# A streaming encoder layer: the sample's value block and output turn over all 128 rows of the array instead of 64

**Trace summary.** The page is one execution under the profiler, slowest core; times in us unless marked ns, Lnnn a source line. Parts: engine busy times, 40 slices in busy tenths (PEclk is TensorE's granted clock), DMA queues, the critical chain, the costliest instruction groups (busy, mean ns, idle before and its releaser), DMA issues.

```text
span 1171.8 us, 22786 instructions
## 1 busy us (share of the span) xinstructions
PE 1141.7 (97%) x8318; PEld 1085.8 (93%) x8318; DVE 482.7 (41%) x908; ACT 426.5 (36%) x905; POOL 504.0 (43%) x420
## 2 busy tenths in 40 slices
PE   6999999999999999999999899999999999999897
PEld 5888988888888889999999899999999999999897
DVE  3433344555554662112442367214313511442655
ACT  6344444444445444232223353212222221233352
POOL 4533334344543533333445554544434443444641
PEclk9999999999999999999999999999999999999899
DMA  7322222223223222232222212322222222222122
GB/s 218 110 85 90 79 84 70 69 84 93 84 77 88 84 84 64 81 101 81 81 81 82 62 55 74 106 81 81 81 82 86 82 81 81 81 81 86 48 73 81
DMA packets 165097, 98.78 MB, mean 84 GB/s; under 512 B 6393, under 2 KB 160242, under 8 KB 165042
## 3 DMA queue, kind: packets, MB, share of 16 engines
q1 hardware_dynamic: 160114, 83.62, 24.6%
q0 software_dynamic: 4928, 14.42, 3.7%
HBM read 88.57 MB, written 11.02 MB: 85 GB/s over the span
## 4 chain that ended last, share of the span: by engine, by line
PE 91%; DVE 6%; ACT 1%; issue 1%; DMA 1%; SPq 0%; DVEq 0%; ACTq 0%
PE proj L1354 75%; PE turn_out L1516 3%; PE score L1434 3%; PE turn_out L1495 2%; PE turn_out L1511 1%; DVE wide L1220 1%; PE turn_out L1466 1%; PE score L1441 1%; DVE hT L1249 1%; ACT prob L684 1%; DMA x_tm<-x_sample 1%; DVE prob L1043 1%; PE score L1382 1%; PE turn_out L1528 1%; DVE act_lo L1238 1%
## 5 line engine op out<-in xcount | busy, mean ns | idle before, releaser
L465 POOL TENSOR_TENSOR w_lo<-w_raw,w_hi 128x512 fp32r<-128x512 f32 x292 | 394.2, 1353 | 585.8 <-ACT w_hi L632 585.4
L1354 PE MATMUL proj<-act_hi,w_hi 128*128 128x288 f32 x1600 | 362.4, 308 | 8.6 <-DVE act_lo L1238 3.5
L1354 PE MATMUL proj<-act_lo,w_hi 128*128 128x288 f32 x1600 | 344.1, 297 | 0.0
L1354 PE MATMUL proj<-act_hi,w_lo 128*128 128x288 f32 x1600 | 343.4, 296 | 0.0
L632 ACT ACTIVATE w_hi<-w_raw 128x512 fp32r<-128x512 f32 x292 | 182.2, 627 | 378.8 <-PE proj L1354 377.8
L1354 PEld LDWEIGHTS proj<-act_hi,w_hi 128*128 128x128 f32 x1600 | 255.2, 190 | 29.2 <-issue 16.6
L1354 PEld LDWEIGHTS proj<-act_hi,w_lo 128*128 128x128 f32 x1600 | 258.8, 190 | 0.0
L1354 PEld LDWEIGHTS proj<-act_lo,w_hi 128*128 128x128 f32 x1600 | 258.7, 190 | 0.0
L1354 PE MATMUL proj<-mid_hi,w_lo 128*128 128x288 f32 x640 | 137.3, 295 | 0.0
L1354 PE MATMUL proj<-mid_hi,w_hi 128*128 128x288 f32 x640 | 137.3, 295 | 0.0
L1354 PE MATMUL proj<-mid_lo,w_hi 128*128 128x288 f32 x640 | 137.2, 295 | 0.0
(11 more groups left out here) (203 smaller groups left out, 1082.9 us busy)
## 6 DMA issues: line engine op xcount, KB each, us to landing
w_raw<-w_in SPq DMA_DIRECT2D x72, 256.0 KB, 2.9
w_raw<-w_up SPq DMA_DIRECT2D x64, 256.0 KB, 2.8
w_raw<-w_down SPq DMA_DIRECT2D x64, 256.0 KB, 2.8
w_raw<-w_gate SPq DMA_DIRECT2D x32, 256.0 KB, 2.7
w_raw<-w_branch_b SPq DMA_DIRECT2D x16, 256.0 KB, 2.9
w_raw<-w_out SPq DMA_DIRECT2D x16, 256.0 KB, 2.8
w_raw<-w_ple_gate SPq DMA_DIRECT2D x16, 256.0 KB, 2.8
out<-k_tm POOLq DMA_DIRECT2D x12, 256.0 KB, 3.7
```

Source lines behind the costliest of these rows:

```text
L465: pool.tensor_tensor(w_lo[:, slot], w_raw[:, slot], w_hi[:, slot].bitcast(F32), ALU.subtract).then_inc(lo_done, 1)
L1354: last = pe.matmul(out[:, h], w[:, slot, at], x[:, k, HALF * h:HALF * h + HALF], start=(k == 0 and s == 0), stop=(k == blocks - 1 and s == 2))
```

**Starting point.**

| | before |
|---|---|
| median of 3 runs | 1174.48 us (1174.08 to 1174.96) |
| the profiled execution, its own time | 1173.4 us |
| span of its profile | 1171.8 us |
| mean granted TensorE clock, share of full speed | 0.993 |
| TensorE matmul busy | 1141.7 us (97%), 8318 instructions |
| TensorE weight load busy | 1085.8 us (93%) |
| VectorE / ScalarE / GpSimd busy | 482.7 (41%) / 426.5 (36%) / 504.0 us (43%) |
| chain that ended last, by engine | TensorE 91%, VectorE 6%, others 1% each or less |
| stretch 60 to 466 us (attention): TensorE busy | 402.45 of 406.00 us, granted clock 1.00 |

**Reference program.**

```python
# sample, mixer B (mixer A is alike, with a bias table and one softmax map)
k = jnp.concatenate([cb_k, kb], axis=1)      # 512 cached + 64 new keys
v = jnp.concatenate([cb_v, vb], axis=1)      # 512 cached + 64 new values
p = softmax(q @ k.T * 64**-0.5 - slope * dist)
a = p[component 0] - lam * p[component 1]
o = a @ v                                    # (64 queries, 128), sum over 576 keys
o = rms_norm(o, sub_g) * (1.0 - lam0)
...
mix = (g_A * (oA @ w_branch_a) + g_B * (oB @ w_branch_b)) @ w_out
h = h + rms_norm(mix); h = h + rms_norm(relu(rms_norm(h) @ w_up)**2 @ w_down)
h = h + sigmoid(h @ w_ple_gate) * rms_norm(ple @ w_ple)
```

**Patch.** The sample's value block and its probabilities are read over all 128 partitions, and `out_tail` turns a 128x128 block with the full identity. The rows 64 to 127 of the value block are set to zero once at the start; those of the output block were already zero. The turn now writes 128 columns of `turn`; as before only the first 64 of them are read.

```diff
                 dve.memset(q_pad[b][:, :], 0.0)
                 dve.memset(o_tm[b][SMP:P, QB - 1], 0.0)
                 dve.memset(o_ms[SMP:P, b, QB - 1:QB], 0.0)
+
+            dve.memset(v_tm[SMP:P, QB - 1], 0.0)
...
                         if i == QB - 1:
                             for j in range(QB):
                                 p_t, v = ((probT[0][:, P * j:P * j + P], cv[:, P * j:P * j + P]) if j < QB - 1 else
-                                          (probT[1][0:SMP, 0:P], v_tm[0:SMP, j]))
+                                          (probT[1][:, 0:P], v_tm[:, j]))
                                 last = pe.matmul(outp[:, 0:P], p_t, v, start=(j == 0), stop=(j == QB - 1))
...
             def out_tail(b):
-                return pe.transpose(turn[:, 2 * P:2 * P + SMP], o_tm[b][0:SMP, QB - 1], ident[0:SMP, 0:SMP])
+                return pe.transpose(turn[:, 2 * P:3 * P], o_tm[b][:, QB - 1], ident[:, :])
```

**Outcome.** The kernel needs nearly the same time, 0.29% less.

| | before | after |
|---|---|---|
| median of 7 runs | 1174.48 us (1172.14 to 1175.10) | 1170.47 us (1168.75 to 1172.32) |
| ratio | 1 | 0.9971, 95% interval 0.9962 to 0.9981 |
| the profiled execution, its own time | 1173.4 us | 1172.32 us |
| span of its profile | 1171.8 us | 1170.7 us |
| TensorE matmul busy | 1141.7 us | 1135.5 us |

The kernel is faster by 0.29%, 3.4 us by the ratio (4.0 us between the medians); the forecast was 6.4 us, 1168.1 us in a range of 1166.4 to 1171.2 us, and the measured median lies inside that range.

What follows compares the result with a forecast made beforehand. The prediction took TensorE to bound the attention. Savings of 3.9 us on the values and 3.2 us on the turns gave 7.1 us, 1167.4 us at best; about 0.7 us off for waits made 1168.1 us, range 1166.4 to 1171.2 us.

Steps and rivals of the forecast that it cites:

- 3.9 and 3.2, 7.1 us in all: TensorE in attention: 0.32 us saved per sum over values, 0.27 us per turn of outputs, twelve of each.
- a TensorE that comes sooner will now and then wait: Attention: TensorE would sometimes wait for VectorE or ScalarE, which it hardly did before; about 0.7 us taken off the saving.
- busy 402.45 of 406.00 us: Attention, 60 to 466 us: TensorE is the bound, so a shorter stream there shows at the end almost in full.
- a TensorE that is sooner makes VectorE wait no longer: Attention: TensorE finishes nothing VectorE waits for any later, so no new stall of size was expected.
- The rival in the forecast: Fuller array lowers the granted clock by 0.7%, about 8 us, outweighing 7.1 us, ending at 1175.6 us; chance of slower 0.03.
- the one clearing of half a block: Kernel start, on VectorE, while input transfers are awaited: happens once and was counted as nothing.

**Why the prediction was right in direction and half too hopeful.**

The forecast was 1168.1 us in a range of 1166.4 to 1171.2 us. The change brought 1174.48 us down to 1170.47 us: inside the range near its slow end, with 3.4 us gained by the ratio where 6.4 us were forecast.

**The cause of the gain.** Both changed instructions used 64 rows of the array between neighbours that use 128, and each change of rows left a hole. With all 128 rows a site of the values became 0.37 us shorter (1.40 to 1.03 us) and a site of the turn 0.28 us (0.41 to 0.13 us), 7.8 us in all over twelve sites of each kind (4.3 us from the values, 3.5 us from the turns). The forecast had 3.9 and 3.2, 7.1 us in all, so this part of it was right, and a little low. Zero rows cost TensorE nothing that the rows show. It is the change of rows that costs and not the 64-row instruction as such. At the kernel's start, before the change, the first instructions of three successive turns over 64 rows in a row begin 0.16 and 0.10 us apart (start us, us):

```profile
12.03 0.36 PE L1393 MATMUL score<-ident,x_tm 64*128 64x64 f32 x1 [1.67 <-DMA x_tm<-x_sample]
12.19 0.31 PE L1393 MATMUL turn_out<-ident,x_tm 64*128 64x64 f32 x1
12.29 0.42 PE L1393 MATMUL proj<-ident,x_tm 64*128 64x64 f32 x2
```

while a single one between 128-row neighbours took 0.38 us more than none at all. The Trainium skill says in "TensorEngine Tiling (Array Packing)", section Key Properties, that "Mode switching requires drain". If an instruction over 64 rows counts as another mode, the traces agree, with these 0.37 and 0.28 us.

**The step that failed: "a TensorE that comes sooner will now and then wait", put at 0.7 us.** TensorE's waits in the attention grew from 3.1 to 7.2 us, by 4.1 us, and 7.8 - 4.1 = 3.7 us is about what the change brought (ratio 0.9971 of 1174.48 us: 3.4 us). The forecast took "busy 402.45 of 406.00 us" for proof that TensorE had the way to itself. It only says that the other engines came just in time, not by how much. It also argued that a TensorE that is sooner makes VectorE wait no longer, which is so, but the stall came on the other side: TensorE reached a result that VectorE and ScalarE did not have ready any sooner. In each of the seven passages between mixer B units VectorE starts a chain when the projection ends, ahead of the sum over values: scaled queries 0.76 us, two copies that pad the sample's queries, 1.23 to 1.31 and 0.19 to 0.77 us, then the sample's outputs; ScalarE's square and copy of the values follow, and then TensorE's turn of the keys. Two of the seven already show a wait before (0.7 us in all). In the other five ScalarE's copy of the values ended only 0.11 to 0.15 us before the turn of the keys began (in one of them at 384.58 us against 384.69 us), and where TensorE waits for that copy the two lie 0.05 to 0.15 us apart as well. So there was almost no slack, and of the 0.35 us saved beside such a chain 0.15 us at most could be kept.

**The main cause of the measured outcome** is this: the turn of the outputs pays whole, and the values pay nothing, because VectorE's chain is as long as TensorE's work beside it. With the turn alone changed the kernel took 1170.37 us (ratio 0.9971, the ratio of the full change). With the values alone changed it took 1173.30 us (ratio 0.9999), though TensorE had 4.3 us less to do. With the two padding copies moved out of the passage to the middle of the unit the full change took 1164.11 us, and the kernel without the change 1171.55 us: 7.4 us between them, nearly the 7.8 us of the sites.

**Why the values paid nothing at all,** and not the 1.9 us of their five sites outside these passages: the chain grew. VectorE's rows from 180 to 466 us, the two copies, before and then after (xcount | busy us, mean ns | idle before):

```profile
L1003 DVE COPY q_pad<-qT 64x64 f32<-64x64 f32 x8 | 10.1, 1261 | 0.3
L1004 DVE COPY q_pad<-qT 64x64 f32<-64x64 f32 x8 | 3.3, 408 | 0.1
```

```profile
L1005 DVE COPY q_pad<-qT 64x64 f32<-64x64 f32 x8 | 10.2, 1273 | 0.3
L1006 DVE COPY q_pad<-qT 64x64 f32<-64x64 f32 x8 | 5.0, 624 | 0.1
```

The second copy took 0.77 us in three of eight units before and in six of eight after, 1.7 us more in sum (5.0 - 3.3). The three units in which it grew, by 0.58 us each, are all in passages, and TensorE's hold ahead of the keys' turn (what its step has above 0.26 us) shows it: it grew by 0.87 to 0.94 us in these three, and by 0.26 to 0.35 us in the other four. That makes about the 4.1 us, of which 1.7 us is the longer copy and the rest nearly all of the 2.5 us that the sum over values had saved there. With the values alone changed the second copy was long in six of eight as well, in the same units; with ScalarE's order changed on top of the full change it was five, and in the two other traces without the change of the values (the turn alone, and ScalarE's order alone) it was three, as before. So the second copy is long more often where TensorE's sum is shorter; why is not settled.

**What was not the cause.** ScalarE was named by the wait (4.2 us for its copy of the values), and it only passed the delay on: with that copy made before ScalarE's square the kernel took 1170.14 us, no better, and the 4.2 us stood against VectorE's combination of the probabilities instead. The rival in the forecast, a lower granted clock that ends at 1175.6 us, did not come. The two profiled executions do differ a little from 466 to 700 us (stretch, us; busy us and count of TensorE matmul, weight load, VectorE, ScalarE, GpSimd; granted clock, DMA share, GB/s), before and then after:

```profile
466.00:700.00 234.00, 228.75 (x1689) 227.31 (x1690) 78.06 (x91) 76.60 (x122) 105.84 (x74) 0.99 0.27 79
```

```profile
466.00:700.00 234.00, 228.80 (x1680) 227.36 (x1678) 77.26 (x89) 75.81 (x120) 104.60 (x73) 0.98 0.27 78
```

The mean granted clock of a run lay between 0.992 and 0.995 after the change, with a median of 0.993, and was 0.993 in the profile before. The spans of the two profiles differ by only 1.1 us, although from the first sum over values to the last turn of outputs the profile after is 2.9 us shorter (76.26 to 463.66 us against 75.34 to 465.65 us). About 0.9 us of that is lost ahead of it, at the start, where inputs landed later, and 0.9 us behind it, where the stretch with the lower granted clock lies. The repeated runs do not rest on this one execution.

**Counted as nothing, and rightly so:** the one clearing of half a block on VectorE at the start. It took 0.17 us at 1.94 us, before TensorE's first instruction at 2.69 us, and with the values alone changed, which has it too, the first sum over values began at 74.69 us, against 75.34 us in the kernel before, which hasn't.

**What to carry to other kernels.**

An instruction over part of the array's rows, alone between full ones, costs about 0.3 us here; filling the rest with zeros is cheap where the zeros are written once. Before crediting a saving on an engine that is 99% busy, look at each handover for how long the thing it waits for had been ready: where that was 0.1 us, another engine's chain was next. And when a wait names an engine, follow the chain of waits further back before changing that engine's order: here the name was ScalarE, and what cured it was to move two VectorE copies that nobody needed yet.

**What the runs showed of the hardware that was not expected.**

A change in the array's columns costs nothing that shows: the keys' turn over 128*64 and the 128*128 projection behind it start 0.03 us apart (52.76 and 52.79 us, before), as a 128*128 turn and the projection behind it do (88.50 and 88.53 us, after). In these rows only the change of rows shows a cost.

The same 64x64 copy on VectorE takes 0.18 us or 1.2 us. In one passage between mixer B units, after the change (start us, us; VectorE, then GpSimd):

```profile
378.88 1.24 DVE L1005 COPY q_pad<-qT 64x64 f32<-64x64 f32 x1
380.13 0.77 DVE L1006 COPY q_pad<-qT 64x64 f32<-64x64 f32 x1
```

```profile
378.79 1.28 POOL L465 TENSOR_TENSOR w_lo<-w_raw,w_hi 128x512 fp32r<-128x512 f32 x1 [3.29 <-ACT w_hi L632]
380.02 0.79 POOL L551 DMA_DIRECT2D cv<-cache_b_v  x1
```

The first copy starts 0.09 us behind GpSimd's subtraction and ends 0.05 us behind it; the second starts 0.11 us behind GpSimd's issue of a transfer and ends 0.09 us behind that. Moved to the middle of the unit, where no work of GpSimd runs beside them, both copies took their short time in all twelve units (the full change with this move; minimum/median/maximum ns, first and last start us):

```profile
L1010 DVE COPY q_pad<-qT x12: 179/181/183, 52.6 to 415.6; 64x64 f32<-64x64 f32 x12
L1011 DVE COPY q_pad<-qT x12: 192/192/192, 52.8 to 415.8; 64x64 f32<-64x64 f32 x12
```

By the Trainium skill, "SBUF — State Buffer", section "SBUF: two separate sides", VectorE's copies of this kind (float32, from SBUF to SBUF) and GpSimd share a pair of ports that is "an exclusive lock, not a bandwidth split", held for the whole instruction by the one that starts first. The first copy agrees: in the traces before and after the change it runs beside GpSimd's subtraction in all twelve units and takes 1.23 us or more. The second agrees where it takes 0.77 us, but in five of eight units before the change it ran in 0.19 us beside the same issue, at the same distance from its start (0.10 to 0.12 us). There the measurement decides, and the issue did not hold the copy up; what makes the difference stays open.
